# The low parts of the projections' weights: from GpSimd to DVE

**Profile.** The page is one execution under the profiler, slowest core; times in us unless marked ns, Lnnn a source line. Parts: engine busy times, 40 slices in busy tenths (PEclk is TensorE's granted clock), DMA queues, the critical chain, the costliest instruction groups (busy, mean ns, idle before and its releaser), DMA issues.

```text
span 762.6 us, 10745 instructions
## 1 busy us (share of the span) xinstructions
PE 704.2 (92%) x3804; PEld 588.7 (77%) x3804; DVE 499.4 (65%) x1010; ACT 415.7 (55%) x866; POOL 362.8 (48%) x299
## 2 busy tenths in 40 slices
PE   0589897899999999999999899999998999999995
PEld 0368686688888878888888788888886887888884
DVE  4898797756754777567547765665576654545566
ACT  5536563755675665556657555676663665323222
POOL 1000553358784554697846536767565563211100
PEclk9999998999999999999999999999999998999999
DMA  9941131223341300233313002354222168692222
GB/s 338 403 175 55 56 139 55 85 70 109 128 152 56 111 29 29 70 125 124 141 63 103 28 29 84 112 178 153 98 76 73 46 226 285 202 322 83 84 106 115
DMA packets 36117, 93.66 MB, mean 123 GB/s; under 512 B 4312, under 2 KB 5976, under 8 KB 35552
## 3 DMA queue, kind: packets, MB, share of 16 engines
q1 hardware_dynamic: 29104, 74.23, 27.3%
q0 software_dynamic: 5376, 14.68, 6.1%
q10 hardware_dynamic: 1584, 4.05, 1.3%
HBM read 69.33 MB, written 23.63 MB: 122 GB/s over the span
## 4 chain that ended last, share of the span: by engine, by line
PE 77%; DVE 8%; ACT 7%; issue 2%; DMA 2%; POOL 2%; SPq 1%; DVEq 0%; ACTq 0%; POOLq 0%
PE psum L1541 12%; PE psum L1448 12%; PE psum L1450 11%; PE psum L1449 11%; PE psum L1529 8%; PE psum L1505 7%; PE psum L1474 4%; PE psum L1473 4%; DMA stacks_early<-in_w_ada_t 2%; DVE work L1149 2%; DVE stacks L1117 2%; PE psum L1429 2%; PE psum L1418 2%; ACT work L858 1%; ACT work L859 1%
## 5 line engine op out<-in xcount | busy, mean ns | idle before, releaser
L1448 PE MATMUL psum<-h_hi,w_hi 128*128 128x512 f32 x464 | 194.4, 419 | 5.1 <-DVE stacks L1117 5.1
L1450 PE MATMUL psum<-h_hi,w_lo 128*128 128x512 f32 x464 | 184.2, 397 | 0.0
L1449 PE MATMUL psum<-h_lo,w_hi 128*128 128x512 f32 x464 | 183.1, 395 | 0.0
L674 POOL TENSOR_TENSOR work<-work 128x127 f32<-128x127 f32 (+3 forms) x64 | 81.1, 1268 | 156.1 <-DVE work L1149 156.1
L898 ACT ACTIVATE pt_hi<-psum 128x512 fp32r<-128x512 f32 (+1 forms) x192 | 87.8, 490 | 109.9 <-PE psum L1505 106.7
L1210 DVE TENSOR_TENSOR pt_lo<-psum,pt_hi 128x512 fp32r<-128x512 f32 (+1 forms) x192 | 101.1, 553 | 58.3 <-ACT pt_hi L898 56.0
L1149 DVE TENSOR_TENSOR_SCAN work<-work 128x128 f32<-128x128 f32 (+3 forms) x64 | 100.9, 1579 | 39.8 <-ACT work L859 39.7
L1448 PEld LDWEIGHTS psum<-h_hi,w_hi 128*128 128x128 f32 x464 | 89.2, 192 | 21.4 <-issue 6.5
L1450 PEld LDWEIGHTS psum<-h_hi,w_lo 128*128 128x128 f32 x464 | 88.3, 190 | 20.6
L1449 PEld LDWEIGHTS psum<-h_lo,w_hi 128*128 128x128 f32 x464 | 89.1, 192 | 15.5
L1505 PE MATMUL psum<-ident,work 128*128 128x128 f32 x576 | 89.0, 282 | 12.1 <-POOL work L674 8.0
(11 more groups left out here) (169 smaller groups left out, 1310.2 us busy)
## 6 DMA issues: line engine op xcount, KB each, us to landing
w_raw<-in_w_blocks SPq DMA_DIRECT2D x30, 512.0 KB, 4.0
w_split_scratch<-work SPq DMA_DIRECT2D x16, 512.0 KB, 3.0
work<-in_w_ada_t SPq DMA_DIRECT2D x10, 512.0 KB, 10.9
y_split_scratch<-work SPq DMA_DIRECT2D x10, 512.0 KB, 3.5
v_stack_early<-in_w_ada_t SPq DMA_DIRECT2D x8, 512.0 KB, 3.3
work<-forget_scratch SPq DMA_DIRECT2D x8, 512.0 KB, 5.0
work<-in_w_out SPq DMA_DIRECT2D x16, 256.0 KB, 2.9
stacks<-y_split_scratch POOLq DMA_DIRECT2D x4, 1024.0 KB, 7.7
```

What stands on the lines that cost most here:

```text
L1448: nc.tensor.matmul(bank, hi, h_hi[:, c_, cols], start=(c_ == 0), stop=False)
L1449: nc.tensor.matmul(bank, hi, h_lo[:, c_, cols], start=False, stop=False)
L1450: last = nc.tensor.matmul(bank, lo, h_hi[:, c_, cols], start=False, stop=(c_ == DC - 1))
```

**Old kernel.**

| | before |
|---|---|
| time, median of 3 runs | 766.0 us (764.43 to 766.13) |
| profiled execution, its own time | 764.48 us |
| its span | 762.6 us |
| TensorE products (PE) busy | 704.2 us, 92% |
| TensorE weight loads (PEld) busy | 588.7 us, 77% |
| VectorE (DVE) busy | 499.4 us, 65% |
| ScalarE (ACT) busy | 415.7 us, 55% |
| GpSimd (POOL) busy | 362.8 us, 48% |
| the 29 high parts on GpSimd, L621 | 35.1 us, 1211 ns each |
| the 29 low parts on GpSimd, L623 | 82.5 us, 2846 ns each |

**Computes.**

```python
h = rmsnorm(x, g_norm) * (1.0 + scale) + shift
z = h @ w_in                                  # q, k, v of both kinds, gate path, forget logits
q_sb, k_sb, v_sb, q_fx, k_fx, v_fx, g_path, f_logit = jnp.split(z, split_points, axis=-1)
o_sb = stick_breaking_attention(q_sb, k_sb, v_sb)   # sigmoid(z) * prod of (1 - sigmoid(z)) behind it
o_fx = forgetting_attention(q_fx, k_fx, v_fx, log_sigmoid(f_logit + b_f))
y = concat(rmsnorm(o_sb), rmsnorm(o_fx)) * g_grp * silu(g_path)
out = rmsnorm(x + (1.0 + gate) * (y @ w_out), g_final)
```

**Modification.** GpSimd forms only `w_hi`. DVE waits for it and forms `w_lo`: at the end of its second step of each group of four, and for the first such block between two outputs of the first projections.

```diff
--- before.py
+++ after.py
@@ -616,11 +616,9 @@
 
                 before = b - N_FIRST if b < N_FIRST + 2 else b - 2
                 pool.wait_ge(s_proj, unit_no[blocks[before] + (1,)] + 1)
-                hi, lo = w_parts(b)
+                hi = w_parts(b)[0]
                 pool.wait_ge(s_wraw, 16 * (b - N_FIRST + 2))
                 nc.gpsimd.tensor_scalar(hi, w_raw[:], 1.0, 1.0, ALU.mult, ALU.mult).then_inc(s_whi, 1)
-                pool.wait_ge(s_whi, b + 1)
-                nc.gpsimd.tensor_tensor(lo, w_raw[:], hi.bitcast(fp32), ALU.subtract).then_inc(s_wlo, 1)
 
             def do_job(n):
 
@@ -1233,6 +1231,12 @@
                 nc.vector.tensor_tensor_scan(CUM[0][0:8, :], G_T[0:8, :], CUM[1][0:8, :], 0.0, ALU.add,
                                              ALU.add).then_inc(s_f, 1)
 
+            def w_lo_part(b):
+
+                hi, lo = w_parts(b)
+                dve.wait_ge(s_whi, b + 1)
+                nc.vector.tensor_tensor(lo, w_raw[:], hi.bitcast(fp32), ALU.subtract).then_inc(s_wlo, 1)
+
             def split_y(m, source):
 
                 hi, lo = y_parts(m)
@@ -1280,6 +1284,8 @@
             scores_out(1)
             for u in range(N_FIRST, 2 * N_FIRST):
                 proj_out(u)
+                if units[u][1] == "f":
+                    w_lo_part(N_FIRST)
             vt_out(0, 0)
             for g in range(UNITS):
                 p, i = g // STEPS, g % STEPS
@@ -1322,6 +1328,9 @@
                     proj_out(u, second=False)
                 if i % 2 == 0 and 2 * N_FIRST < u < len(units) + 1:
                     proj_out(u - 1, first=False)
+                b = N_FIRST + 4 * p + i // 4 + 1
+                if i % 4 == 1 and b < len(blocks):
+                    w_lo_part(b)
             values_out(GROUPS - 1)
 
 
```

**Estimate beforehand.** TensorE, busy 92% of the span, was taken to bound the kernel, so only its few gaps counted. The terms 0.65 x 3 + 0.75 - 1.9 gave +0.8 us, hence 766.8 us, range 763.4 to 769.2 us.

**Effect.** The edit cost 0.83% of the run time.

| | before | after |
|---|---|---|
| time, median | 765.21 us (764.26 to 766.13, 4 runs) | 771.56 us (769.93 to 773.07, 4 runs) |
| ratio | | 1.0083, 95% interval 1.0059 to 1.0108 |
| profiled execution: its time, its span | 764.48, 762.6 us | 769.93, 768.0 us |
| DVE busy | 499.4 us | 528.4 us |
| GpSimd busy | 362.8 us | 286.6 us |

A forecast was written before the change was run, and what follows sets the result against it.

The forecast's parts named there:

- In most steps both engines have slack and neither counts: Outside the second group of four steps in stick-breaking pairs and the start, moved subtractions of about 1.22 us cost nothing.
- the start: First projection behind the first blocks must wait for the low part now formed on DVE: +0.75 us.
- the four waits for GpSimd: TensorE waited 8.0 us in four places for GpSimd's last factor of the stick-breaking weights (L674) before the change.
- Steps 5 to 8, the step worked out at length: Second group of four steps, stick-breaking pairs: GpSimd's wait becomes DVE's, +0.65 us in three pairs; last gains 1 to 2.5.
- The way to the other side: DVE and GpSimd overlap freely, most of the 8.0 us returns, nothing new waits: about 761.5 us; faster by over 0.3%: 0.25.

**Why the prediction was wrong.**

Forecast were 766.8 us and no change beyond 0.3% as the likeliest case; measured were 771.56 us, 0.8% slower.

**The step that failed** is "In most steps both engines have slack and neither counts", by which every place but the start and the four waits for GpSimd was put at nothing. At the end of step 13 of a stick-breaking pair DVE has none. The next thing on its list is the low part of V, which frees the PSUM bank that TensorE's next transposes need; a subtraction of 1.2 us in front of it makes TensorE wait 0.97 to 0.98 us and the pair end 1.0 us later. This is the main cause of the measured loss: with these 7 of the 29 subtractions alone on DVE, and the other 22 on GpSimd as before, the kernel took 769.84 us against 765.11, 4.7 us more, and TensorE's waits for V rose from 0.6 to 4.8 us, with no other new wait above 0.6 us. With the same 7 moved behind V's low parts, all 29 still on DVE, those waits were 0.6 us again. So neither DVE's load nor the amount moved made them, but the place in DVE's list. In the profiled execution this step cost 4.4 of the 5.4 us. The sum had no term for it: it went by waits that TensorE had before the change, and this one arose where there had been almost none.

**Steps 5 to 8, the step worked out at length, went as told, but for its size.** The prediction said that GpSimd's wait would turn into one for DVE, because `w_lo` and GpSimd's last factor, both with two SBUF inputs, exclude one another: 274.95 us for the end of `w_lo` and 278.2 for the keys' low parts. The trace has 275.90 and 279.05 us, in a stretch 1.06 us late: 274.84 and 277.99. The four waits for GpSimd (8.0 us) became waits for DVE in the same places (7.9 us), and the two pairs that were forecast to lose 0.65 us lost 0.43 and 0.41. The first pair was forecast to lose 0.65 and lost nothing; the seventh to gain 1 to 2.5 us and gained 0.4, as its wait of 2.5 us for GpSimd became one of 2.2 for DVE. Even that leans on the clock: in the kernel before it fell there (0.57 from 574 to 578 us), in the changed kernel it stayed full and TensorE waited another 1.16 us for the keys' low parts. With the start's 0.67 us, below, these terms add up to +0.9 us against the forecast's +0.8; as single ones missed by up to 1.5 us, that is luck. A subtraction on DVE was put at 1.22 us; the 29 took 45.1 us, 1.56 us each on the mean. That DVE and GpSimd get in each other's way with such operands is also what the Trainium skill says: GPSIMD Engine Reference, section 8, names contention of GpSimd with DVE instructions that have two SBUF inputs. The trace agrees: 1.87 us for `w_lo` behind GpSimd's factor, against 1.20 us where GpSimd was idle.

**The start held.** The first projection behind the first blocks was to come 0.75 us later. It waits 0.74 us for `w_lo`. The first scores of the profiled execution started 0.88 us later than before (77.52 and 76.64), the first copy of an attention output 1.55 us, so the change added 0.67 us. The 0.88 us lie ahead of any moved subtraction and go with a fall of the clock from 42 to 46 us; in a kernel that has the change but step 13's 7 parts back on GpSimd, with the same start and a full clock there, the two were 0.04 and 0.66 us late, and with the start left as before and only step 13's part moved 0.31 and 0.32 us. The timeline after:

```profile
81.52 0.68 DVE L1136 TENSOR_TENSOR work<-psum,work 8x512 f32<-8x512 f32 x1
...
82.12 1.20 DVE L1238 TENSOR_TENSOR w_lo<-w_raw,w_hi 128x1024 fp32r<-128x1024 f32 x1
...
82.34 0.30 PE L1514 MATMUL psum<-ident,work 128*128 128x128 f32 x1 [3.19 <-DVE work L1136]
...
83.38 0.79 PE L1457 MATMUL psum<-h_hi,w_hi 128*128 128x512 f32 x1 [0.74 <-DVE w_lo L1238]
```

**The way to the other side** that the prediction named, 761.5 us by free overlap of the two engines, is refuted by the 1.87 us above. The other 22 subtractions are not free either: with the 7 given back to GpSimd the kernel took 768.78 us against 765.23. In that profiled execution most of the loss sits between steps 6 and 8 of the third and seventh pairs (1.9 and 2.3 us); in the third TensorE's granted clock was 0.76 and 0.81 in two stretches of 4 us in which it was full in the changed kernel's, and in the seventh it was 0.50 from 578 to 582 us, again full in the changed kernel's. The parts do not add (4.7 and 3.6 us alone, 6.35 together); the changed kernel's profiled execution had the waits there without the fall of the clock. Why the clock fell in one kernel and not in the other, behind waits of the same length, stays open, and so does where it fell in the executions without a profile, of which only the mean clock is on record.

**What to carry to other kernels.**

When work moves to an engine with idle time, look at the instruction that comes next in its list, at every place where the work lands, and ask who waits for that: an engine that is idle a third of the time can still have no slack at the one point where it frees a bank. Waits that exist before a change show only what it can give back; what it can take is found by walking through the new order step by step. And a wait that goes away can be replaced by one for the engine that took the work, so the 8.0 us that TensorE had waited for GpSimd were never 8.0 us to be had. Last, look at the granted clock of both kernels, stretch by stretch, before a small difference is put down to a wait: the kernel before alone took 762.37 us at a mean clock of 0.983 and 768.78 us at 0.975, as wide a span as the whole loss.

**What was not expected of the hardware.**

- Two instructions with two SBUF inputs, one on DVE and one on GpSimd, ran almost one after the other, and the one that started first kept its time: `w_lo` took 1.87 us on DVE when it came 1.21 us after the start of a 2.00 us instruction of GpSimd, 2.77 us when it came 0.30 us after one of 1.99 us, and 1.19 us when it started 0.16 us before GpSimd's, which then took 2.89 us:

```profile
L1238 DVE TENSOR_TENSOR w_lo<-w_raw,w_hi x29: 1193/1317/2771, 82.1 to 613.7; 128x1024 fp32r<-128x1024 f32 x29
```

- TensorE's clock fell to its lower level (1.2 of 2.4 GHz) for a part of a stretch behind two waits of 1.1 and 1.2 us with eight transposes between them in one kernel (0.85 and 0.72 on the mean of two stretches of 4 us), and stayed full behind waits of the same length in another (1.00 in both). In the third pair steps 6 to 8 then cost 1.86 us against the kernel before, in place of 0.43, so that between two profiled executions 4.2 us taken out of TensorE's waits for V brought nothing (768.0 us both), and 1.7 us between the medians.
